# Four query tiles side by side behind the input norm of the second block

## What was changed

A new helper multiplies the four query tiles together: for each input tile k it does the three matmuls of all four output tiles, before it waits for the next k. The four tiles stay open in their four banks until k = 7. The three warm-up matmuls ahead of the first tile move into it. On VectorE and on ScalarE the split of block SECOND+2 is put directly behind the norm; before, VectorE did it behind the two operations on the attention bias, and ScalarE behind the copy of the first query tile.

```diff
+            def four_tiles(name, n0, fresh):
+
+                ps = [opened((name, i)) for i in range(4)]
+                keep_warm(ps[0], 3)
+                w = [weights(n0 + b, 256) for b in range(2)]
+                for b in range(2):
+                    split(n0 + b)
+                for k, hi, lo in xs:
+                    pe.wait_ge(*fresh(k))
+                    for i in range(4):
+                        h, l = w[i // 2]
+                        c = slice(128 * (i % 2), 128 * (i % 2) + 128)
+                        pe.matmul(ps[i], h[:, k, c], hi, start=k == 0, stop=False)
+                        pe.matmul(ps[i], h[:, k, c], lo, start=False, stop=False)
+                        mm = pe.matmul(ps[i], l[:, k, c], hi, start=False, stop=k == KT - 1)
+                        if k == KT - 1:
+                            bank.filled(mm, (name, i))
@@ tensor engine, linear()
-                    tile((name, i), weights(n0 + i // 2, 256), c, xs, fresh if i == 0 else None, 3 if name == "q2" and i == 0 else 0)
+                    tile((name, i), weights(n0 + i // 2, 256), c, xs, fresh if i == 0 else None)
@@ tensor engine, second block
             layer_norm(6)
-            linear("q2", SECOND, 4, lambda k: x((6, k)))
+            four_tiles("q2", SECOND, lambda k: x((6, k)))
             linear("k2", SECOND + 2, 4)
@@ VectorE
             layer_norm(6, "lnig", "lnib", 0)
+            cuts_to(SECOND + 2)
             dve.wait_ge(bias_in, 16)
```

## The program it belongs to

```python
def second_block(x, ...):
    x = layer_norm(x, ln_in_g, ln_in_b)
    for i in range(DEPTH_2):
        proj = x @ w_in[i]
        y_attn = chunked_band_attention(proj[..., Q0:K0], proj[..., K0:V0], proj[..., V0:RW0], rel_bias)
...
```

## The kernel as it stood

| what | before |
| --- | --- |
| median of 3 runs | 2754.01 us (2746.56 to 2760.47) |
| span of the profiled execution | 2756.3 us |
| its own time | among the three runs above; the profile gives its span alone |
| PE busy | 2588.3 us (94%), 14616 matmuls |
| DVE busy | 1462.2 us (53%) |
| ACT busy | 1085.0 us (39%) |
| PE's share of the chain that ended last | 79% (DVE 9%) |

### One profiled run, no edit

The page is one execution under the profiler, slowest core; times in us unless marked ns, Lnnn a source line. Parts: engine busy times, 40 slices in busy tenths (PEclk is TensorE's granted clock), DMA queues, the critical chain, the costliest instruction groups (busy, mean ns, idle before and its releaser), DMA issues.

```text
span 2756.3 us, 35741 instructions
## 1 busy us (share of the span) xinstructions
PE 2588.3 (94%) x14616; PEld 1908.2 (69%) x14616; DVE 1462.2 (53%) x2520; ACT 1085.0 (39%) x1725; POOL 155.8 (6%) x133
## 2 busy tenths in 40 slices
PE   5999999999999989999999999999999989999777
PEld 4777677888877777777888877666766658733226
DVE  4787556545546698555646455445434525422227
ACT  3436544333334435654424233344322324233235
POOL 1410000000000320000000000000000000022210
PEclk9999999999999999999999999999999989899998
DMA  4322232223221332232232222312111124699991
GB/s 152 115 81 85 88 123 99 92 93 106 88 96 56 124 100 90 86 118 97 94 105 92 92 92 91 118 46 88 49 50 43 36 96 145 243 371 394 400 366 75
DMA packets 70283, 342.97 MB, mean 124 GB/s; under 512 B 11618, under 2 KB 12514, under 8 KB 37220
## 3 DMA queue, kind: packets, MB, share of 16 engines
q1 hardware_dynamic: 64996, 332.22, 33.8%
q0 software_dynamic: 5120, 8.40, 0.9%
HBM read 312.26 MB, written 28.31 MB: 124 GB/s over the span
## 4 chain that ended last, share of the span: by engine, by line
PE 79%; DVE 9%; SPq 4%; ACT 4%; DMA 3%; issue 2%; POOLq 0%; DVEq 0%; ACTq 0%
PE bank L900 15%; PE bank L902 15%; PE bank L901 15%; SPq L3356 4%; PE bank L1090 4%; PE bank L1091 3%; PE bank L1092 3%; PE bank L2326 2%; PE bank L3223 2%; PE bank L1134 2%; DVE wl L1345 1%; PE bank L1164 1%; PE bank L1154 1%; DMA raw<-in_WE 1%; PE bank L2313 1%
## 5 line engine op out<-in xcount | busy, mean ns | idle before, releaser
L900 PE MATMUL bank<-XH,wh 128*128 128x512 f32 x1328 | 526.9, 397 | 14.1 <-DVE XL L1386 9.9
L901 PE MATMUL bank<-XL,wh 128*128 128x512 f32 x1328 | 519.3, 391 | 0.0
L902 PE MATMUL bank<-XH,wl 128*128 128x512 f32 x1328 | 519.2, 391 | 0.0
L1345 DVE TENSOR_TENSOR wl<-raw,wh 128x2048 fp32r<-128x2048 f32 (+1 forms) x165 | 367.2, 2227 | 156.8 <-ACT wh L1867 156.7
L1867 ACT ACTIVATE wh<-raw 128x2048 fp32r<-128x2048 f32 (+1 forms) x165 | 303.5, 1841 | 176.9 <-DMA raw<-in_W 176.8
L900 PEld LDWEIGHTS bank<-XH,wh 128*128 128x128 f32 x1328 | 249.7, 188 | 89.7 <-DVE XL L1386 19.5
L902 PEld LDWEIGHTS bank<-XH,wl 128*128 128x128 f32 x1328 | 249.8, 188 | 53.9
L901 PEld LDWEIGHTS bank<-XL,wh 128*128 128x128 f32 x1328 | 250.2, 188 | 50.9 <-issue 0.2
L900 PE MATMUL bank<-arena_rounded,wh 128*128 128x512 f32 x576 | 229.4, 398 | 5.3 <-DVE arena_rounded L1581 3.2
L902 PE MATMUL bank<-arena_rounded,wl 128*128 128x512 f32 x576 | 228.4, 396 | 0.0
L901 PE MATMUL bank<-arena_rounded,wh 128*128 128x512 f32 x576 | 228.3, 396 | 0.0
(11 more groups left out here) (529 smaller groups left out, 3989.2 us busy)
## 6 DMA issues: line engine op xcount, KB each, us to landing
raw<-in_W SPq DMA_DIRECT2D x153, 1024.0 KB, 4.9
arena<-in_WE SPq DMA_DIRECT2D x31, 1024.0 KB
wh_full<-in_WE SPq DMA_DIRECT2D x15, 1024.0 KB
raw<-in_WE SPq DMA_DIRECT2D x15, 1024.0 KB
gsave<-scr SPq DMA_DIRECT2D x48, 256.0 KB
scr<-gsave SPq DMA_DIRECT2D x48, 256.0 KB, 3.9
XH_full<-in_WE SPq DMA_DIRECT2D x10, 1024.0 KB
XL_full<-in_WE SPq DMA_DIRECT2D x10, 1024.0 KB
```

Of the source, the lines that this page charges most:

```text
L900: pe.matmul(ps[0:c.stop - c.start, :], h[:, k, c], hi, start=i == 0, stop=False)
L901: pe.matmul(ps[0:c.stop - c.start, :], h[:, k, c], lo, start=False, stop=False)
L902: mm = pe.matmul(ps[0:c.stop - c.start, :], l[:, k, c], hi, start=False, stop=i == len(xs) - 1)
L1345: w_lo.inc(dve.tensor_tensor(wl[:, i % 3, 0:k], raw[:, i % 3, 0:k], wh[:, i % 3, 0:k].bitcast(F32), ALU.subtract), i)
```

## Expected

The prediction took VectorE's input tiles, one per 1.78 us, then TensorE to set the pace where the change acts. It summed 2754 - 5 + 0.5 to about 2749.5 us, range 2742 to 2757 us.

## On the chip

Run time stayed within half a per cent, down by 0.24%.

The changed kernel takes 2747.35 us (median of 16 runs, 2739.85 to 2756.01), the kernel before 2753.7 us (median of 16, 2746.56 to 2773.66). The ratio of the two is 0.9976 with a 95% interval of 0.9964 to 0.9987. That is 6.6 us less, with 3.6 to 9.9 us inside the interval: a small gain, clear of the noise.

A forecast was written before the change was run, and what follows sets the result against it.

The forecast's parts named there:

- The 0.5 us added back in the sum: Last term of the forecast sum, 2754 - 5 + 0.5; the prediction's text mentions about 0.5 us for slow first query matmuls.
- All 96 query matmuls in 21.8 us and 0.5 us for a slow start: Four query tiles on TensorE: all matmuls take 21.8 us from 1738.37, plus about 0.5 us as the first run slowly.
- the borders of the query tiles before the change: Kernel before, TensorE: second query tile starts at 1749.30 us, first key tile at 1765.68; keys could start 5.0 us earlier.
- too late by a good microsecond: First key block's low part, unmoved, ends at 1761.9 us, keys could start at 1760.7; the moved split ends near 1752.
- just in time or a microsecond late: Second key block's load: issued near 1759.3 us, expected to land at 1765 to 1767, wanted by TensorE at 1771.6.
- The slower case: Second key block and every later load of the ring land late, TensorE stalls over 5 us, time ends at 2759 us.

## Review

### Why the prediction was right, and where it slipped

The main cause of the measured outcome is TensorE's idle time at the end of the norm. VectorE finishes an input tile of the second block every 1.78 us, one query tile makes of it only three matmuls (0.68 us), and TensorE waited about 0.8 us before five of the eight. Each of the five cost 1.78 - 0.68 = 1.10 us from start to start, as the first matmul behind a wait is also slower, 5.5 of the 5.78 us in all. With twelve matmuls (2.72 us) for each input tile it never waits, and the first key tile begins 22.21 us after the first query matmul instead of 27.99. The stage, from the first query matmul to the first value matmul, took 44.14 us instead of 49.75, 5.61 us less. The whole kernel took 2747.35 us against 2753.7 us, a ratio of 0.9976 (0.9964 to 0.9987).

- **The verdict and the time.** Forecast were 2749.5 us, 0.16% less, and a time within 0.5% of before. Measured are 2747.35 us, 0.24% less. This held, and the forecast saving of 4.5 us lies in the measured interval of 3.6 to 9.9 us. But the stated range, 2742 to 2757 us, holds the time of the kernel before as well, so the time alone says little for the mechanism; the distances in the traces do.
- **The 0.5 us added back in the sum.** The forecast took 5.0 us off and added 0.5 without a word for what. The slow start of the first matmuls was in the 5.0 already. If the 0.5 stood for a late second key block, the traces show 0.17 us and 0 for that. This term made the forecast gain too small, and so did the misread borders below.
- **All 96 query matmuls in 21.8 us and 0.5 us for a slow start.** Forecast 22.3 us, measured 22.21 us, twice. The page "TensorE: Matmul & The Clock Gate" of the Trainium skill, section "Back-to-back issue gap", gives about 131 ns for each matmul of 512 columns in a sustained stream with weight loads, and about 216 ns for an isolated one at full clock. The trace agrees with neither: here the starts of the 96 key matmuls before lie 21.76/96 us or 226.7 ns apart, each with its own weight load, and the measurement decides.
- **The step that failed in size: the borders of the query tiles before the change.** The prediction let the second query tile start at 1749.30 us and the key tiles at 1765.68 us. Both rows are the first matmul of a tile's last input (k = 7); the borders are three matmuls later, at 1750.01 and 1766.36. So the keys could start 5.78 us earlier and not 5.0. The forecast gain of the stage was too small by that 0.7 us, and the rate of 0.2275 us came out right only because both borders were off alike.
- **The first key block would be "too late by a good microsecond" without the moved split.** The direction was right, the reason was only part of it. The prediction kept VectorE's start at 1759.63 us, behind its two operations on the attention bias. But that operation also needs ScalarE's high part, which would have stood behind the copy of the first query tile, and that copy slides to 20.4 us after the first query matmul when all four tiles become full together. With the tiles side by side and the splits not moved, TensorE idled 2.78 us before the keys, and 2.72 of the 5.61 us were left. With the splits moved and the tiles one by one, the stage took 49.78 us against 49.75: nothing gained.
- **The second key block "just in time or a microsecond late".** It was split within 0.01 us of its time in one execution, at a cost of 0.17 us, and 0.77 us early in another: just in time, and never a microsecond late. Its landing, forecast for 1765 to 1767 us, came 28.8 and 28.1 us after the first query matmul, which is 1767.21 and 1766.45 on the time axis of the trace before. The two 2 MB transfers ahead of it (the attention bias and the store of hT) hold it back: with only two tiles side by side its load went out 3.2 us behind the issue of the store of hT, and landed 16.70 us behind it; in the kernel before it went out 7.4 us behind and landed 16.74 us behind. The page "DMA: Bandwidth & Descriptors" of the Trainium skill, section "Issuing engines are not separate DMA queues", says that DMAs started by different engines run on the same 16 DMA engines and interleave. Here SyncE starts them all, and the trace agrees that they share: the 1 MB took 7.8 us from issue to landing, where it takes 4.9 us in the median. What the prediction left out is that the four tiles free both query blocks almost together, so the load of the block behind went out 1.36 us later beside this one and took 8.8 us. How much of the 7.8 us is the store's and how much that load's is open.
- **The slower case, a stall of more than 5 us that all later loads inherit,** had no part in it: from the first value matmul to the end the changed kernel took 967.33 and 968.78 us, the kernel before 968.18.
- **How much side by side.** Two tiles side by side and then two one by one brought 4.16 of the 5.61 us; six matmuls fill most of the 1.78 us between two inputs already. The remaining 1.45 us need the other two tiles.

What stays open is the 1.0 us between the stage's 5.61 us and the 6.6 us of the medians. It is inside the interval, and no row shows a second source.

### What to carry to other kernels

Where a product has to follow a producer input by input, compare the consumer's work per input with the producer's step (here 0.68 against 1.78 us), and open as many output tiles side by side as make it larger (by these figures three would do, 9 matmuls or 2.04 us; that is an estimate, no run has three); here the gain was the idle time in between, and nothing beyond it was seen. Then look at what hung on the old finishing order: tiles that become full together delay every copy, split and buffer release that stood behind the first of them, and work placed behind such a copy has to be moved ahead of it. Buffers that come free together also send their loads out together. When reading borders off a timeline, count the rows: all groups of three matmuls look alike, and the last group of one tile is easily taken for the first of the next.

### What the runs showed of the hardware

The same program reaches the same point at different times. Up to the first query matmul all five programs do the same work, yet it starts at 1734.95 to 1740.63 us in the six traces. A part of this, 0.85 us between the two traces shown here, goes with the granted clock. These are the windows of the norm's first part in the kernel before (the columns as above, the granted clock third from the end):

```profile
1718.00:1724.00 6.00, 5.33 (x27) 3.12 (x25) 3.12 (x6) 1.72 (x3) 0.00 (x0) 1.00 0.52 178
1724.00:1732.00 8.00, 7.03 (x16) 1.25 (x16) 3.89 (x7) 5.07 (x9) 0.00 (x0) 1.00 0.00 0
```

And these are the windows of the same part in the changed kernel:

```profile
1719.00:1726.00 7.00, 6.49 (x28) 3.86 (x26) 3.26 (x6) 2.24 (x4) 0.00 (x0) 0.82 0.43 152
1726.00:1734.00 8.00, 7.72 (x17) 1.26 (x16) 3.77 (x7) 4.67 (x9) 0.00 (x0) 0.94 0.00 0
```

One execution kept full clock (2.4 GHz) in this part of the norm, the other fell to 0.82 and 0.94 of it on the average of these stretches (from 1724.0 to 1726.4 it stood at 0.50, the level of 1.2 GHz, behind two groups of eight short matmuls with waits of 0.17 and 0.35 us, which the kernel before ran with the same waits at 1.00). The whole norm took 0.85 us longer there (from the first warm-up matmul at 1718.58 to 1740.63, 22.05 us, against 1717.17 to 1738.37, 21.20 us). In the four traces of the experiments it took 21.20 us too. The rest of the spread arises before this norm and is not traced here. It shows why a gain of 5.6 us in 2750 is better read from distances inside the stage than from spans.
